# Squares, roots, index key and top-k rounds regrouped in the front of a three-block transformer kernel

## The edit

The squares of x are added up by GpSimd, and one product with ones sums them over the partitions. The two roots come ahead of the sines and cosines of the rotation, which ScalarE now makes behind the first tile. The 64 columns of the index key and the 24 small columns share one unit, loaded by ScalarE's queue in two strided pieces; two products with doubled constants (`idx_double`) write the key and its swap to both halves of the partitions. The rotations of the index queries stand ahead of the gate differences in VectorE's order, the modulation units (`rest_unit`) lie elsewhere, and the top-k rounds go two to a step, the last twelve among steps h = 0 to 5. Constants but for the rotation's frequencies are loaded behind the ring.

```diff
+REST_FIRST_AT = (3, 7)
+ROUNDS_AT = REL_FIRST + 4
...
-        gate_up = sb("gate_up", [GRANK, GH * GDK])
+        gate_up = sb("gate_up", [P, GH * GDK])
...
+        doubles = G["st"].rearrange("p a b c -> p (a b c)")[0:IDIM, 800:800 + 2 * P]
+        SMALL_AT = IDIM
+        GLOW = slice(SMALL_AT, SMALL_AT + GRANK)
+        SMALL = slice(SMALL_AT, SMALL_AT + GRANK + IH)
...
-                for k in range(2 * j, 2 * j + 2):
-                    if k == 0:
-                        claim(6, ("n0", "ss"))
-                    pe.wait_ge(sem("x_squared"), k + 1)
-                    mm = pe.matmul(ps[:, 6, :], ones[:, :], sq[:, k % 2, :], start=k == 0, stop=k == KC - 1)
-                    mm.then_inc(sem("x_summed") if k < KC - 1 else full[6], 1)
+                if j == ADA_UNITS - 2:
+                    claim(6, ("n0", "ss"))
+                    pe.wait_ge(sem("x_summed"), KC - 1)
+                    pe.matmul(ps[:, 6, :], ones[:, :], tail_sum, start=True, stop=True).then_inc(full[6], 1)
...
-                stream("ab", 0, 1)
-                stream("ab", 17, 1)
                 late = 3
-                rows = slice(0, GRANK + IH)
-                b, b12 = next_bank(), next_bank()
+                rows = slice(0, SMALL.stop)
+                b, b8 = next_bank(), next_bank()
                 claim(b, "misc", True)
-                claim(b12, ("qk", 12), True)
+                claim(b8, ("qk", 8), True)
                 s = unit()
...
-                        at = slice(n * P, n * P + GRANK + IH)
+                        at = slice(n * P, n * P + SMALL.stop)
...
-                        s12 = unit()
-                        with_unit(("qk", 12))
+                        s8 = unit()
+                        with_unit(("qk", 8))
                     if n >= late:
-                        mm = products(ps[:, b12, :], s12, n - late, *x_halves(n - late), n == late, n == KC + late - 1)
-                mm.then_inc(emptied[s12], 1)
+                        mm = products(ps[:, b8, :], s8, n - late, *x_halves(n - late), n == late, n == KC + late - 1)
+                mm.then_inc(emptied[s8], 1)
+            stream("ab", 0, 1)
+            stream("ab", 17, 1)
+            stream("ab", 13, 4)
             first_pair()
 
...
+                pe.wait_ge(sem("consts_loaded"), 16)
...
-            stream("ab", 13, 4)
-            for n, t in enumerate(TURN_ORDER[:5]):
-                if n == 2:
-                    idx_swap(12)
-                if n:
-                    fm_tile(("qk", t), next_bank(), x_halves,
-                            halfway=(lambda: idx_swap(TURN_ORDER[n - 1])) if n > 1 else gate_in)
+            def idx_double():
+
+                claim(0, ("qk", 12))
+                claim(7, ("qk_swap", 12))
+                pe.wait_ge(sem("idx_copied"), 1)
+                pe.wait_ge(sem("doubles_made"), 1)
+                for part, b in enumerate((0, 7)):
+                    pe.matmul(ps[:, b, :], doubles[:, part * P:(part + 1) * P], L0["idx"][0:IDIM, 4, :],
+                              start=True, stop=True).then_inc(full[b], 1)
+            fm_tile(("qk", 9), next_bank(), x_halves, halfway=gate_in)
+            idx_double()
+            fm_tile(("qk", 10), next_bank(), x_halves, halfway=lambda: idx_swap(8))
+            idx_swap(9)
+            fm_tile(("qk", 11), next_bank(), x_halves, halfway=lambda: idx_swap(10))
...
                     idx_swap(11)
-                    rest_sum(0, 6)
-                elif m == 6:
-                    rest_sum(1, 6)
+                elif m in REST_FIRST_AT:
+                    rest_sum(REST_FIRST_AT.index(m), 6)
...
-        n_ring = n_units - n_first
+        n_ring = n_units - n_first - 1
...
-            for s in range(RING):
-                sp.dma_start(ring[:, s, :], stream_dram[n_first + s, :, :]).then_inc(filled[s], 16)
+            for s in range(1, RING):
+                sp.dma_start(ring[:, s, :], stream_dram[n_first + 1 + s, :, :]).then_inc(filled[s], 16)
+            sp.dma_start(consts[:, 0:FREQS_AT], A["consts"][:, 0:FREQS_AT]).then_inc(sem("consts_loaded"), 16)
...
-                    sp.dma_start(ring[:, s, :], stream_dram[i * RING + (n_first + s), :, :]).then_inc(filled[s], 16)
+                    sp.dma_start(ring[:, s, :], stream_dram[i * RING + (n_first + 1 + s), :, :]).then_inc(filled[s], 16)
...
+            act.dma_start(consts[:, FREQS_AT:], A["consts"][:, FREQS_AT:]).then_inc(sem("freqs_loaded"), 16)
             act.dma_start(xres[:, :, :], A["x"]).then_inc(sem("x_loaded"), 16)
-            act.dma_start(consts[:, :], A["consts"]).then_inc(sem("consts_loaded"), 16)
-            act.dma_start(gate_up[:, :], A["gate_up"]).then_inc(sem("gate_up_loaded"), 16)
+            columns = ring[:, 0, :].rearrange("p (k c) -> p k c", c=P)
+            small_unit, key_unit = (stream_dram[n_first + n, :, :].rearrange("p (k c) -> p k c", c=P) for n in range(2))
+            act.dma_start(columns[:, :, 0:IDIM], key_unit[:, :, 0:IDIM]).then_inc(sem("key_columns"), 16)
+            act.dma_start(columns[:, :, IDIM:P], small_unit[:, :, 0:P - IDIM]).then_inc(filled[0], 16)
+            act.dma_start(gate_up[GLOW, :], A["gate_up"]).then_inc(sem("gate_up_loaded"), 16)
...
-            for n, width in enumerate(("128", "64")):
-                sine, cosine = tab("sin" + width), tab("cos" + width)
-                act.wait_ge(sem("angles"), n + 1)
-                link(f(cosine, sine, ACT.Abs))
-                f(cosine, cosine, ACT.Sin, scale=-1.0, bias=small[:, 14:15])
-                f(sine, sine, ACT.Sin, scale=C("sign")[:, n:n + 1]).then_inc(sem("rope_tables"), 2)
-            tables()
             root("n0")
...
-            drain(f(glow[0:GRANK + IH, :], ps[0:GRANK + IH, b, :], ACT.Copy), b)
+            f(L0["idx"][0:IDIM, 4, :], ps[0:IDIM, b, :], ACT.Copy).then_inc(sem("idx_copied"), 1)
+            drain(f(glow[SMALL, :], ps[SMALL, b, :], ACT.Copy), b)
+            for n, width in enumerate(("128", "64")):
+                sine, cosine = tab("sin" + width), tab("cos" + width)
+                act.wait_ge(sem("angles"), n + 1)
+                link(f(cosine, sine, ACT.Abs))
+                f(cosine, cosine, ACT.Sin, scale=-1.0, bias=small[:, 14:15])
+                f(sine, sine, ACT.Sin, scale=C("sign")[:, n:n + 1]).then_inc(sem("rope_tables"), 2)
+            tables()
...
-            idx_copy(0)
+            idx_copy(1)
...
-            for n in range(1, 5):
+            rest_load(2)
+            for n in range(2, 5):
                 if n >= 3:
                     gla_exps(n - 3)
                 idx_copy(n)
-                rest_load(n + 1)
+                if n == 2:
+                    rest_load(3)
...
-                if m == 1:
-                    rest_out(0)
-                elif m == 6:
-                    rest_out(1)
-                if m in (1, 3, 4, 5):
-                    rest_load(6 + (1, 3, 4, 5).index(m))
+                if m in REST_FIRST_AT:
+                    rest_out(REST_FIRST_AT.index(m))
+                if 1 <= m <= 6:
...
             pool.wait_ge(sem("small_ready"), 1)
+            for k in range(1, KC):
+                pool.wait_ge(sem("x_squared"), k + 1)
+                if k > 1:
+                    pool.wait_ge(sem("x_summed"), k - 1)
+                pool.tensor_tensor(tail_sum, sq[:, 0, :] if k == 1 else tail_sum, sq[:, k % 2, :], ALU.add)\
+                    .then_inc(sem("x_summed"), 1)
+            pool.wait_ge(sem("key_columns"), 16)
...
-            dve.wait_ge(sem("rope_tables"), 4)
+            dve.wait_ge(sem("consts_loaded"), 16)
+            for part, name in enumerate(("ident", "swap64")):
+                ins = dve.tensor_copy(doubles[:, part * P:(part + 1) * P].rearrange("p (a b) -> p a b", b=IDIM),
+                                      C(name)[0:IDIM, 0:IDIM].unsqueeze(1).broadcast_to((IDIM, 2, IDIM)))
+            ins.then_inc(sem("doubles_made"), 1)
+            for n in range(2):
+                rest_unit(n)
             for p in range(2):
                 b = ready(dve, ("gz", p))
                 dve.wait_ge(sem("gz_abs"), p + 1)
                 drain(ts(G["gb"][:, p, :], ps[:, b, :], V("gate_b", p), 0.0, ALU.add, ALU.min), b)
-            rest_unit(0)
+            dve.wait_ge(sem("rope_tables"), 4)
             idx_rotate(12)
+            idx_rotate(8)
             gla_diffs(0)
-            rest_unit(1)
-            idx_rotate(8)
+            idx_rotate(9)
             gla_diffs(1)
-            for n in range(2, 4):
-                idx_rotate(7 + n)
-                rest_unit(n)
+            idx_rotate(10)
...
+
+            def some_rounds(n):
+                for i, r in rounds[2 * n:2 * n + 2]:
+                    topk_rounds(i, (r,))
...
-                if m in (0, 2, 3, 4):
-                    rest_unit(4 + (0, 2, 3, 4).index(m))
-                if m >= REL_FIRST + 4:
-                    for i, r in rounds[3 * (m - REL_FIRST - 4):3 * (m - REL_FIRST - 3)]:
```

(24 more changed lines are left out.)

## The computation

```python
def ab_mixer(h, positions, w_in, gate_up, gate_b, ...):
    (gq, gk, gv, glow, gr, dq, dk, dv, iq, ik, iw) = split_cols(h @ w_in, AB_SPLITS)
    log_a = log_sigmoid(glow @ gate_up + gate_b) / 16
    o_gla = gla_chunked(gq, gk, gv, log_a)              # 4 heads, chunks of 64
    ...
    iq = rope(iq.reshape(B, S, 8, 64), positions)       # index queries
    ik = rope(ik[:, :, None, :], positions)[:, :, 0, :] # index key, 64 columns
    o_dsa = dsa_attention(q, k, v, iq, ik, iw, 128)     # q, k: normed, then rope

def dsa_attention(q, k, v, iq, ik, iw, n_sel):          # per block of 128 queries
    rel = relu(einsum('bqhd,bsd->bqhs', iqb, ik))
    score = einsum('bqhs,bqh->bqs', rel, iwb) * idx_scale
    _, sel = top_k(where(causal, score, -inf), n_sel)   # then softmax attention over sel

for layer in range(2):
    mod = silu(c) @ ada_w[layer] + ada_b[layer]
    sh1, sc1, g1, sh2, sc2, g2 = split(mod, 6)
    h = rms_norm(x, mix_norm[layer]) * (1 + sc1) + sh1  # x: 512 x 1024, fp32
    x = x + g1 * mixer(h)                               # ab_mixer, then cd_mixer
    h = rms_norm(x, ffn_norm[layer]) * (1 + sc2) + sh2
    x = x + g2 * swiglu(h)
# then a third block: retention, differential attention, gated convolution, feed-forward
```

## Where the time went without the edit

| what | value |
|---|---|
| median of 3 runs | 2639.36 us (2637.82 to 2640.22) |
| profiled execution: its own time, its span | 2637.38 us, 2635.6 us |
| TensorE (PE) busy | 2564.9 us, 97% |
| VectorE (DVE) busy | 1034.0 us, 39% |
| ScalarE (ACT) busy | 452.0 us, 17% |
| GpSimd (POOL) busy | 1679.7 us, 64% |
| TensorE busy from 0 to 50 us | 29.1 us |

### Its profile

One profiled execution on the slowest core, in us unless ns is written; L12 is line 12 of the kernel. 1 busy time (PEld: TensorE's weight loads), 2 busy tenths in 40 slices (PEclk: granted clock), 3 DMA queues, 4 the chain that ended last, 5 costly groups with the idle time before them and its releaser, 6 DMA issues.

```text
span 2635.6 us, 32390 instructions
## 1 busy us (share of the span) xinstructions
PE 2564.9 (97%) x12211; PEld 2055.2 (78%) x12211; DVE 1034.0 (39%) x1840; ACT 452.0 (17%) x923; POOL 1679.7 (64%) x784
## 2 busy tenths in 40 slices
PE   6999999999999999999999999999999999999998
PEld 2676777888887778888887777788888888888886
DVE  5797655444347453111040032104343224431332
ACT  3213430000012520000011011013443100100000
POOL 2553366777876357777877554673333778777774
PEclk9999999999999999999999999999999999999999
DMA  6423224555522122233342211221111322222222
GB/s 233 136 72 117 75 96 160 185 182 173 194 92 72 41 80 88 97 98 100 104 149 88 72 56 65 80 96 49 41 41 49 121 94 96 96 96 96 96 96 88
DMA packets 72699, 267.34 MB, mean 101 GB/s; under 512 B 8080, under 2 KB 8352, under 8 KB 72096
## 3 DMA queue, kind: packets, MB, share of 16 engines
q1 hardware_dynamic: 59616, 214.98, 24.4%
q10 hardware_dynamic: 12992, 51.06, 5.7%
HBM read 261.81 MB, written 4.19 MB: 101 GB/s over the span
## 4 chain that ended last, share of the span: by engine, by line
PE 89%; DVE 6%; issue 2%; DMA 1%; ACT 1%; POOL 0%; SPq 0%; DVEq 0%; POOLq 0%
PE ps L384 24%; PE ps L385 24%; PE ps L386 24%; PE ps L1134 2%; PE ps L581 1%; PE ps L583 1%; PE ps L582 1%; DVE big L2229 1%; DVE big L2228 1%; PE ps L1065 1%; PE ps L1151 1%; PE ps L591 1%; PE ps L1121 1%; PE ps L1138 1%; DVE big L2387 1%
## 5 line engine op out<-in xcount | busy, mean ns | idle before, releaser
L1827 POOL TENSOR_TENSOR uppers<-ring,ones 128x1024 fp32r<-128x1024 f32 x390 | 742.8, 1905 | 898.4 <-DMA ring<-in_stream 898.2
L1830 POOL TENSOR_TENSOR lowers<-ring,uppers 128x1024 fp32r<-128x1024 f32 x390 | 938.9, 2407 | 30.6
L384 PE MATMUL ps<-x_hi,uppers 128*128 128x512 f32 x1128 | 457.3, 405 | 3.3 <-DVE small L1972 3.3
L386 PE MATMUL ps<-x_hi,lowers 128*128 128x512 f32 x1128 | 442.3, 392 | 0.0
L385 PE MATMUL ps<-x_lo,uppers 128*128 128x512 f32 x1128 | 442.2, 392 | 0.0
L384 PE MATMUL ps<-hid,uppers 128*128 128x512 f32 x736 | 290.4, 395 | 0.0
L386 PE MATMUL ps<-hid,lowers 128*128 128x512 f32 x736 | 287.0, 390 | 0.0
L384 PE MATMUL ps<-h_hi,uppers 128*128 128x264 f32 (+1 forms) x832 | 285.6, 343 | 1.2 <-DVE big L2523 0.6
L385 PE MATMUL ps<-hid,uppers 128*128 128x512 f32 x736 | 286.7, 390 | 0.0
L385 PE MATMUL ps<-h_lo,uppers 128*128 128x264 f32 (+1 forms) x832 | 279.2, 336 | 0.0
L386 PE MATMUL ps<-h_hi,lowers 128*128 128x264 f32 (+1 forms) x832 | 278.3, 335 | 0.0
(11 more groups left out here) (336 smaller groups left out, 3351.0 us busy)
## 6 DMA issues: line engine op xcount, KB each, us to landing
ring<-in_stream SPq DMA_DIRECT2D x390, 512.0 KB, 3.3
sq<-in_ada_late ACTq DMA_DIRECT2D x20, 512.0 KB, 3.2
rs<-in_ada_late ACTq DMA_DIRECT2D x20, 512.0 KB, 5.1
big<-in_ada_late ACTq DMA_DIRECT2D x16, 512.0 KB, 4.5
big<-in_stream SPq DMA_DIRECT2D x12, 512.0 KB, 17.1
gate<-in_ada_rest ACTq DMA_DIRECT2D x12, 512.0 KB, 3.2
big<-in_ada_rest ACTq DMA_DIRECT2D x12, 512.0 KB, 3.5
hbuf<-in_stream SPq DMA_DIRECT2D x4, 512.0 KB, 8.5
```

The source lines that it names most:

```text
L384: pe.matmul(out, upper, hi, start=start, stop=False)
L386: return pe.matmul(out, lower, hi, start=False, stop=stop)
L1827: pool.tensor_tensor(uppers[:, s, :], w, ones[:, 0:1].broadcast_to((P, UNIT)), ALU.mult)\
L1830: pool.tensor_tensor(lowers[:, s, :], w, uppers[:, s, :].bitcast(F32), ALU.subtract)\
```

## On the chip

Change in run time: +0.56%.

The changed kernel takes 2651.21 us (median; 2650.1 to 2653.53), the kernel before 2637.82 us beside it: a ratio of 1.0056, 95% interval 1.0045 to 1.0068. It is 0.56% slower.

A forecast was written before the change was run, and what follows sets the result against it. TensorE was taken to lead, held back three times in the first 220 us and 97% busy after. Front 4, missing tile 4.5, rotations 2 and top-k 2 gave 12.5 us off 2639.4, so 2627 us, range 2620 to 2634.

The forecast's parts named there:

- the front: First modulation: without three of four pairs of ones-products, the last sixteen one-column products begin near 41 us; about 4 us gained.
- the missing tile: Index tiles: one unit falls out, two short fp32 products replace a tile of 24; about 4.5 us of TensorE time goes.
- the rotations: Rotations of the index queries: TensorE's 3.85 us wait for VectorE and its lower clock behind it; 2 us gained.
- The top-k term: Twelve of 48 top-k rounds move behind; 2 us gained, mostly from VectorE's earlier idle gaps, though TensorE's wait may grow.
- The forecast's way to slower: Delayed sines push VectorE back 6 us, rounds among state scans add 10 us of TensorE wait; about 2641 us; slower 0.04.

## Review

### Why the prediction was wrong

The prediction was 2627 us, 12.5 us faster; the kernel became 13.4 us slower (2637.82 to 2651.21 us).

**The step that failed is the front.** The prediction let TensorE's row products of the first modulation end near 34 us and VectorE's first sums at 39.2 us as before, and let TensorE begin its last sixteen one-column products near 41 us, 4 us earlier. It priced what left TensorE and took the work's new places, GpSimd and ScalarE's queue, as free. In the changed kernel the row products ended at 48.5 us and the sums at 60.3, and TensorE's first product of the first tile (the small columns) came 18.2 us later than before (69.60 against 51.39 us).

**The main cause is that VectorE's second set of the rotation's angles now runs against GpSimd's unit splits.** Seven dependent operations, 0.43 to 0.69 us each when GpSimd stands still, took 2.0 to 2.7 us each but the first: every one began during a split of 1.9 to 2.7 us and ended just behind it, 15 us for the set. The kernel before had escaped by the order of times alone: its set ran from 30.68 to 36.30 us, the splits began at 34.05, and only its last operation met one (2.00 us). With nothing changed but GpSimd's splits held until VectorE's sums were made, the set took 4 us and the kernel 2637.15 us, 0.9998 of the kernel before instead of 1.0056: 0.58%, and 14 us between the two medians. Of this some 3 us are TensorE's: after standing for 11.1 us its granted clock was 0.50 (1.2 GHz) and 32 one-column products took 7.1 us, against 3.9 us where it had stood for 1.3.

The Trainium skill's page "SBUF — State Buffer" (section "Who interferes with whom") says that VectorE and GpSimd share a pair of SBUF ports, that an operation of VectorE with two SBUF inputs or in a two-port mode needs it, and that whichever starts first has it for its whole instruction while the other blocks. The trace agrees: both engines were back to back, VectorE got through one operation for each split, and its operations that took one input from PSUM kept their 0.77 us during a split.

**The second cause is the loads' shape.** The 64 key columns and the 24 small columns share a unit through two strided loads, which cut 512 KB into runs of 256 B. The queue then moved 2832 packets in the first 60 us, and ScalarE stood for 6.1 and 12.3 us in issuing; the Silu of c, which the whole first modulation needs, came at 24.2 us instead of 5.1. With the same bytes in whole rows (2 KB runs; the columns then aren't the right ones) there were 1040 packets, no issue took over 0.6 us, and the kernel took 2644.81 us, ratio 1.0022 instead of 1.0056: 0.34% (6 us between the medians, 9 us by the ratios). The Trainium skill's page "DMA: Bandwidth & Descriptors" (section "Why a DMA increments its semaphore by 16 and not by 1") says that one descriptor moves one contiguous run. The packets agree: 2048 runs became 256, 1792 fewer, and so did the packets (2832 to 1040). That issuing then blocks the engine is this trace's finding; what in the queue holds it stays open.

**Together the two are more than the whole loss.** With the loads issued by SyncE and the splits held, the kernel took 2628.82 us, 0.9967 of the kernel before. By ratios, each difference uncertain by about 0.15%: splits 0.58% with ScalarE's queue blocked and 0.55% with it free (1.0022 to 0.9967; it was freed by whole rows in the one run and by SyncE in the other), queue 0.34% with the splits running and 0.31% with them held. They are not independent, though. With the loads issued by SyncE alone the kernel took 2635.00 us, 0.9995: a gain of 0.61%, more than the queue's share, and holding the splits as well then added only 0.28%. There the second set of angles began at 32.12 us, before the first split at 33.49, and three of its seven operations escaped. Moving a load also moves the moment at which the two engines meet.

**What was right, and what was luck.** Without the two costs (loads on SyncE, splits held) the first product of the small tile came at 45.9 us, 5.5 us earlier where 4 were forecast. The way there was in part another one: the row products ended at 38.5 us, not near 34, because TensorE stood for 2.7 us for the last of GpSimd's adds of the squares and then ran its last group of row products in 5.3 us instead of 3.6, at a granted clock of 0.67 on average. That this cost little is luck, as VectorE's sums ended at 39.0 us anyway. (The prediction counts sixteen row products per group; it is sixteen in all, four a group, and the times that it read are those of four.) From there to the last swap product of the index tiles the changed kernel needs 43.4 us instead of 49.8 (69.60 to 113.03, 51.39 to 101.18): 6.4 us, where the missing tile and the rotations had been put at 4.5 and 2. TensorE's wait among the rotations shrank only from 3.85 to 3.3 us, but behind the old wait the granted clock was 0.60 from 86.78 to 91.00 us and behind the new ones it stays at 1.00, worth some 1.7 us by an estimate (0.40 of 4.2 us). The whole change without the two costs gains 9 of the 12.5 us.

**The top-k term was mis-sized.** Forecast were 2 us gained, with the remark that the wait might stay or grow. It grew: TensorE's wait for the first two query scales went from 5.4 to 8.9 us. With the two costs removed the lead over the kernel before was 11.8 us at the last swap of the index tiles, 18.0 at the first product of the attention's values and 9.7 at the last swap of the late tiles (the attention's queries): some 2 us lost over the stretch, where 2 had been forecast as gain. With the old spread of the rounds put back as well the lead was 12.1 and then 10.4 us at the last two points and the time 2627.56 us, no clear difference from 2628.82. VectorE, busy for 58 and 57 of the 62 us from 148 to 210 us in these two kernels, sets this stretch, and the order of its rounds only chooses where TensorE waits. The forecast's way to slower (late sines, then rounds among the scans) wasn't the one: TensorE doesn't wait for the sines, and among the index tiles only 3.3 us, for two copies that ScalarE makes behind the gate's exponentials.

**Not tried:** the squares put back on TensorE. The first set of angles, which runs beside GpSimd's adds, took 7.9 us instead of 4.1 (31.28 to 39.18 and 23.55 to 27.61); what the adds alone cost the kernel stays open. With the two costs removed the chain of waits runs through squares and adds, 2.0 us a round, from 17.0 to 32.1 us, and then through TensorE's last row products.

### What to carry to other kernels

Work moved to an engine that looks idle is priced by what runs beside it there: before moving adds to GpSimd, or anything that shifts VectorE's SBUF operations by some microseconds, look in the timeline for GpSimd's long instructions in the new place, and expect the meeting to move with every load that is moved. Keep loads cut into short runs off the queue of an engine that has the next step of the chain to do, or issue them behind it; SyncE's queue, for which only GpSimd's first split waited here (1.3 us), hid 10.9 us of the same blocking. And where an engine's total work sets a stretch, respreading it moves the wait and doesn't remove it.

### What the runs showed of the hardware that was not expected

- Issuing a DMA can hold the engine's sequencer: 256 B runs made the second strided load's issue take 6.1 us and that of the 16 KB gate matrix behind it 12.3 us on ScalarE; the second strided load alone took 10.9 us on SyncE; as whole rows all took about 0.5 us.
- Against back-to-back splits of GpSimd, the chain of short VectorE operations with all their tensors in SBUF advanced by one operation for each split, so its price was set by the length of GpSimd's instructions (1.9 to 2.7 us) and not by its own (0.43 to 0.69 us). Operations with one input in PSUM kept their 0.77 us beside a split.
